# Sixteen stores of solved systems leave the scalar engine's instruction stream and stand between weight panels on SyncE

## The chip, the cores and the metric

The kernel runs on the 8 cores of one Trainium2 chip, one launch, no traffic between cores. The metric is the device time in microseconds of the slowest core. Names of engines are those of the profile: PE (matmul), PEld (its weight loads), DVE (vector), ACT (scalar), POOL (GpSimd), SP (SyncE). A letter q behind a name (ACTq, SPq) is that engine's instruction sequencer, which issues DMAs and waits on semaphores.

## What is computed

One layer of a hybrid decoder. One input projection feeds a latent attention branch (16 heads) and an RWKV-7 branch (16 heads of 64 by 64 state); both are gated, projected, merged and projected again. There is a prompt of 512 tokens and 8 sample sequences of 8 tokens with a paged cache of 4096 past tokens. The step of the reference that matters here is the recurrence, token by token:

```python
def step(S, inp):
    r_t, d_t, k_t, v_t, kk_t, a_t = inp
    Sk = jnp.einsum('bhij,bhj->bhi', S, kk_t)
    S = S * d_t[:, :, None, :] - Sk[..., None] * (kk_t * a_t)[:, :, None, :] + v_t[..., None] * k_t[:, :, None, :]
    return S, jnp.einsum('bhij,bhj->bhi', S, r_t)
```

The kernel takes it in chunks of 64 tokens. Inside a chunk the steps form a unit triangular system for each head and chunk, which is inverted once; then one matrix product per chunk takes the place of 64 steps.

## The kernel before, in words

Each core owns 64 prompt tokens and one sample sequence. Heads go in 8 pairs. The program is a list of stages, and each stage adds its part to each engine's own instruction stream; engines meet at semaphores alone.

- `front` and `pairs` normalise the input, project it, and build for each head pair the triangular systems, which SP stores to scratch in DRAM (`rec_a`).
- POOL inverts the systems by forward substitution, 63 steps of a multiply (line 951) and an add (line 953), in two batches of four head pairs. The first batch lies in `at1` and `NT[0]`; when it is inverted, POOL raises the semaphore `solved1` (line 923). Then it clears the second batch's space (line 1033), issues six indirect gathers of the paged cache (line 1050), and inverts the second batch.
- `solved_to_scratch` (lines 959 to 965) stores one inverted batch to scratch (`rec_n`) with 16 DMAs: 2 halves `e`, 4 head pairs `p`, 2 heads `h`. Each moves 8 x 32 rows of 64 numbers, 64 KB in 256 pieces of 256 bytes. For the first batch ACT issues them (line 1408), behind a wait on `solved1` and ahead of the sigmoid of line 1410. For the second POOL does (line 1063). POOL loads the inverses back much later, when the chain over the chunks begins; it then waits for all of these stores (semaphore `nt1_out`, line 1071).
- `attention` runs meanwhile on PE, ACT and DVE. Its weights come in panels of 1 MB through a ring of 4 slots (`M.ring`). SP issues panel n when panel n - 4 has been used (lines 1131 to 1139). Panels 24 to 27 hold the gate `za`, 28 to 30 the query expansion (line 1160), 31 the key expansion (line 1167), 32 and 33 the first half of the gate `zb` (line 974), 34 a transposed key expansion (line 1196).

On PE the order around the change is: the `za` tiles, the query expansion (three groups, one for each of panels 28, 29 and 30), the key expansion of the sample (line 1167), sums of squares (line 1171), the first `zb` tile, a broadcast of the query norms (line 1180), the second `zb` tile, the rotation (line 1184), two more `zb` tiles, the absorbed query (lines 1196 and 1199), then the transposes of the cached keys (line 1206) and the scores of the samples.

PE's line 1206 writes the bank in which the first `zb` tiles stand, so it waits for `zb_ok` (line 1204). DVE gives that at line 1532, after ACT's sigmoid of line 1410. ACT's stream is in order, so the sigmoid stands behind the 16 stores of line 1408:

```python
        act.wait_ge(M.solved1, 1)
        solved_to_scratch(M, act, 0, M.nt1_out)
        used(act, M, N_ZB + 1)
        a.activation(zb[:, 0:4, :], tiles(bank[5]), ACT.Sigmoid).then_inc(zb_sig, 1)
```

Of the kernel before, what the change touches and what calls it, by code (L numbers as in the profile page):

```python
# [60 lines left out]
SLOTS, PAN = 4, 2048  # L61
# [4 lines left out]
N_ZA, N_UQ, N_UK, N_ZB, N_UKT, N_ZB2, N_GA, N_UV, N_UK2 = 24, 28, 31, 32, 34, 35, 37, 41, 42  # L66
# [46 lines left out]
def used(e, M, n):  # L113

    e.wait_ge(M.panel_used, n + 1)
# [813 lines left out]
BATCH = NP // 2  # L929
# [26 lines left out]
    return done + 2 * (n - 1)  # L956


def solved_to_scratch(M, queue, b, signal):

    for e in range(2):
        for p in range(BATCH):
            for h in range(2):
                first, rows = e * RH + p * 2 * NC + h, h * RH
                queue.dma_start(M.rec_n[0:NC, rows + e:rows + RH:2, b * BATCH + p, rows:rows + RH], M.NT[b][first:first + 2 * NC - 1:2]).then_inc(signal, 16)  # L965
# [56 lines left out]
def solver(nc, I, M):  # L1022
# [7 lines left out]
    def _(pool):  # L1030
# [30 lines left out]
        pool.wait_ge(step, done)  # L1061
        pool.wait_ge(M.mp_sb, 4)
        solved_to_scratch(M, pool, 1, M.nt_out)
        for h in range(2):
            pool.dma_start(M.rec_n[NC, h * RH:h * RH + TD, :, h * RH:h * RH + TD].rearrange("j p t -> p j t"), NTs[h:H:2, :, :]).then_inc(M.nt_out, 16)
# [10 lines left out]
def attention(nc, I, O, M):  # L1076
# [52 lines left out]
    @block.sync  # L1129
    def _(sp):  # L1130
        for n in range(N_ZA + SLOTS, N_PA + 2):
            if n == N_PA:
                sp.wait_ge(kinv_ok, NP)
                sp.wait_ge(mx_ok, 1)
                sp.dma_start(O["kinvs"], kinvs[0:TD, :]).then_inc(M.kinv_out, 16)
                for h in range(2):
                    sp.dma_start(O["kinv"][h:h + 1], kinv[h * RH:h * RH + 1, :, SEQ - OWN:SEQ]).then_inc(M.kinv_out, 16)
            used(sp, M, n - SLOTS)
            sp.dma_start(M.ring[:, n % SLOTS, :], I["panels"][n]).then_inc(M.panel_in[n % SLOTS], 16)

    @block.tensor
    def _(pe):
# [239 lines left out]
    def _(act):  # L1382
# [22 lines left out]
        a.activation(rq[0:H, :], bank[7][0:H, 0:NW], ACT.Sqrt, bias=M.eps[0:H, 0:1], scale=1.0 / QK).then_inc(rq_rt, 1)  # L1405

        act.wait_ge(M.solved1, 1)
        solved_to_scratch(M, act, 0, M.nt1_out)
        used(act, M, N_ZB + 1)
        a.activation(zb[:, 0:4, :], tiles(bank[5]), ACT.Sigmoid).then_inc(zb_sig, 1)  # L1410

# [575 lines left out]
def build(nc, I, O):  # L1987
    M = Shared()
    with ExitStack() as whole:
# [32 lines left out]
        M.work = sb("work", WORK)  # L2022
        solver_inputs(nc, I, M)
        attention(nc, I, O, M)
        solver(nc, I, M)
        M.obT, M.m = M.za, M.oaT
# [152 lines left out]
```

## Time and profile before

| | us |
|---|---|
| median of 3 runs (lowest, highest) | 828.54 (826.23, 829.28) |
| profiled execution, first to last instruction of its slowest core (core 7) | 828.7 |
| the same on the other cores | 814.6 to 825.6 |
| busy on core 7: PE, PEld, DVE, POOL, ACT | 709.3, 620.0, 380.1, 304.6, 251.8 |

For the profiled execution no time is listed beside its span. The span lies inside the three runs, 0.2 us above their median, so what lies around it is too small to be told here. Times in what follows count from the span's start on core 7. DMA queue q1 is SP's, q10 is ACT's, q0 is POOL's.

### The profile page before, as it was taken

To read this page: it belongs to the slowest core of one execution; us is meant where nothing else is said; L and a number is where in the kernel's file an instruction comes from. 1 tells how busy PE (TensorE), PEld (TensorE's weight loads), DVE (VectorE), ACT (ScalarE), POOL (GpSimd) and SP (SyncE) were. 2 spreads that over 40 slices of the span, in tenths; PEclk is the share of its full clock that TensorE was granted. 3 is DMA by queue.
4 is the path that set the end of the run, shared out by engine and by line. 5 is a ranking of instruction groups with operands and counts; after the bars stand their busy time and mean duration, and the time that the engine had idled before them with its cause. 6 is when DMAs were issued, how large, how long until landed. Compare 5 with 4: busy or idle time off the path is not lost.

```text
span 828.7 us, 12938 instructions; the slowest of 8 cores (814.6 to 828.7 us)
## 1 busy us (share of the span) xinstructions
PE 709.3 (86%) x4282; PEld 620.0 (75%) x4282; DVE 380.1 (46%) x787; ACT 251.8 (30%) x577; POOL 304.6 (37%) x402
## 2 busy tenths in 40 slices
PE   2699778999999997693999968598989998998997
PEld 1478577889898986582899958498964657987997
DVE  0530453637273638659272223137407865154421
ACT  1322353545445453260453210212206133111000
POOL 5050000000000078888100877888881062234100
PEclk9869898988888888796788866598989999999999
DMA  8799920533143723421136799402600498879673
GB/s 258 230 302 347 318 102 18 164 86 114 36 119 81 191 65 107 86 88 35 27 113 166 258 281 330 120 2 102 203 2 0 146 307 290 262 233 315 198 216 112
DMA packets 84624, 133.22 MB, mean 161 GB/s; under 512 B 53080, under 2 KB 65008, under 8 KB 75344
## 3 DMA queue, kind: packets, MB, share of 16 engines
q1 hardware_dynamic: 72448, 101.68, 40.0%
q0 software_dynamic: 6352, 24.49, 9.6%
q10 hardware_dynamic: 5760, 6.24, 3.0%
q8 instruction: 36, 0.59, 0.3%
q14 instruction: 28, 0.23, 0.1%
HBM read 102.85 MB, written 29.51 MB: 160 GB/s over the span
## 4 chain that ended last, share of the span: by engine, by line
PE 64%; DVE 13%; DMA 6%; ACTq 5%; ACT 5%; issue 4%; DVEq 2%; SPq 0%
PE bank L430 15%; PE bank L974 9%; PE bank L522 5%; ACTq L965 5%; PE bank L537 5%; DMA ring<-in_panels 3%; PE bank L472 2%; PE bank L438 2%; PE bank L1283 2%; PE bank L1234 2%; PE bank L1259 2%; PE bank L1299 2%; PE bank L1805 2%; DVE pa_rn L798 2%; DMA work<-rec_w 1%
## 5 line engine op out<-in xcount | busy, mean ns | idle before, releaser
L430 PE MATMUL bank<-hT,ring 128*128 128x260 f32 (+1 forms) x752 | 168.7, 389 | 0.6 <-ACT pa_sa L623 0.6
L430 PEld LDWEIGHTS bank<-hT,ring 128*128 128x128 f32 x752 | 142.5, 209 | 22.1 <-issue 1.3
L953 POOL TENSOR_TENSOR NT<-NT,solver_tmp 128x462 f32<-128x462 f32 (+46 forms) x126 | 118.9, 944 | 18.1
L951 POOL TENSOR_TENSOR solver_tmp<-at,NT 128x462 f32<-128x462 f32 (+46 forms) x63 | 54.3, 862 | 80.0 <-issue 57.1
L974 PEld LDWEIGHTS bank<-hT,ring 128*128 128x128 f32 x512 | 68.0, 219 | 5.9 <-issue 5.9
L974 PE MATMUL bank<-hT,ring 128*128 128x96 f32 x512 | 68.6, 303 | 4.2 <-DMA ring<-in_panels 4.2
L908 POOL DMA_DIRECT2D at<-rec_a x2 | 1.1, 534 | 175.7 <-DMA rec_b<-pa_bT 175.5
L951 POOL TENSOR_TENSOR solver_tmp<-AT,NT 128x462 f32<-128x462 f32 (+46 forms) x63 | 51.1, 811 | 9.0
L522 PE MATMUL bank<-pa_zI,pa_bdK 128*128 128x192 f32 x144 | 31.3, 372 | 10.1 <-DVE pa_akT L857 10.1
L522 PEld LDWEIGHTS bank<-pa_zI,pa_bdK 128*128 128x128 f32 x144 | 28.4, 222 | 13.0 <-issue 12.2
L503 PE MATMUL bank<-pa_rkp,cst 128*128 128x96 f32 x16 | 4.4, 368 | 34.2 <-DVE pa_rkp L840 34.2
L1783 POOL TENSOR_TENSOR work<-work,dec 128x256 f32<-128x256 f32 x18 | 12.1, 670 | 56.2 <-DVE work L1905 34.1
L798 DVE RECIPROCAL pa_rn<-pa_rn 128x521 f32<-128x521 f32 x8 | 27.3, 3416 | 8.4 <-ACT pa_rn L652 8.4
L771 DVE COPY pa_pxk<-vec 128x1 f32<-128x1 f32 x8 | 1.2, 154 | 64.4 <-ACT pa_tk L597 64.4
L503 PEld LDWEIGHTS bank<-pa_rkp,cst 128*128 128x128 f32 x16 | 3.3, 255 | 34.8 <-issue 34.8
L522 PE MATMUL bank<-pa_zI,pa_bdB 128*128 128x192 f32 x144 | 28.5, 360 | 0.0
L522 PEld LDWEIGHTS bank<-pa_zI,pa_bdB 128*128 128x128 f32 x144 | 27.5, 214 | 0.6
L1592 DVE RECIPROCAL work<-work 128x512 f32<-128x512 f32 x8 | 26.7, 3338 | 1.6 <-ACT work L1446 1.6
L1905 DVE SCALAR_TENSOR_TENSOR work<-bank,dec,work 128x64 f32<-128x64 f32 x72 | 15.5, 278 | 25.1 <-PE bank L1813 24.8
L965 POOL DMA_DIRECT2D rec_n<-NT x16 | 10.6, 674 | 43.8 <-ACT at L1463 43.8
L472 PE MATMUL bank<-pa_la,pa_wlo 128*128 128x260 f32 (+1 forms) x64 | 23.5, 531 | 2.4 <-ACT at L614 2.4
L974 PE MATMUL bank<-at,ring 128*128 128x96 f32 x224 | 25.5, 275 | 0.0
(377 smaller groups left out, 1441.6 us busy)
## 6 DMA issues: line engine op xcount, KB each, us to landing
ring<-in_panels SPq DMA_DIRECT2D x63, 1024.0 KB, 8.2
rec_z<-NT POOLq DMA_DIRECT2D x9, 512.0 KB, 28.1
rec_n<-NT POOLq DMA_DIRECT2D x9, 512.0 KB, 30.6
rec_b<-pa_bT SPq DMA_DIRECT2D x8, 576.0 KB
work<-rec_z SPq DMA_DIRECT2D x8, 512.0 KB, 6.5
work<-rec_b SPq DMA_DIRECT2D x8, 512.0 KB, 7.3
rec_z<-pa_zI SPq DMA_DIRECT2D x16, 144.0 KB, 4.4
rec_v<-pa_akV SPq DMA_DIRECT2D x8, 288.0 KB, 4.3
```

The source lines that it names most:

```text
L430: last = mm(out, w[:, k, :], hT[:, k, cols], start=(k == 0), stop=(k == KT - 1))
L438: last = mm(bank[n][:, 0:HT], w[:, k, n // 2 * P:(n // 2 + 1) * P], hT[:, k, F[n % 2]], start=(k == 0), stop=(k == KT - 1))
L472: last = mm(bank[2 * n + h][:, 0:FS[h].stop - FS[h].start], wlo[:, n, i * P:(i + 1) * P], la[:, FS[h]], start=True, stop=True)
L522: last = mm(b[:, a * 192:(a + 1) * 192], (bdB if kind == "B" else bdK)[par][:, c, :], zI[:, c, :], start=True, stop=True)
L537: last = mm(b[:, a * 96:(a + 1) * 96], lhs, rhs, start=True, stop=True)
L798: v.reciprocal(rn[:, :], rn[:, :])
L951: q.tensor_tensor(t, bc(A[lanes, s, s + 1:n], m, 1), bc(N[lanes, 0:m, s], w, 2), ALU.mult).then_inc(step, 1)
L953: q.tensor_tensor(N[lanes, 0:m, s + 1:n], N[lanes, 0:m, s + 1:n], t, ALU.add).then_inc(step, 1)
L965: queue.dma_start(M.rec_n[0:NC, rows + e:rows + RH:2, b * BATCH + p, rows:rows + RH], M.NT[b][first:first + 2 * NC - 1:2]).then_inc(signal ...
L974: last = nc.tensor.matmul(banks[n // 4][:, (n % 4) * NW:(n % 4 + 1) * NW], w[:, k, (n % 2) * P:(n % 2 + 1) * P], rhs[:, k, :], start=(k == ...
L1234: mm(out, kvT[m % 2][:, (2 * a + r) * P:(2 * a + r + 1) * P], qlT[:, r, :], start=(r == 0), stop=False)
L1592: v.reciprocal(kinv[:, p, :], kinv[:, p, :]).then_inc(kinv_ok, 1)
```

## The change

The 16 stores of the first batch leave ACT's stream. SP issues them, four behind each of the panels 28, 29, 30 and 31: those of head pair 0 behind panel 28, and so on. ACT keeps its wait on `solved1`. Ahead of each four SP now waits on `solved1` too. Bytes, pieces, destination and the semaphore that they raise stay as they were.

```diff
-def solved_to_scratch(M, queue, b, signal):
+def solved_to_scratch(M, queue, b, signal, pairs=range(BATCH)):
     for e in range(2):
-        for p in range(BATCH):
+        for p in pairs:
...
             used(sp, M, n - SLOTS)
             sp.dma_start(M.ring[:, n % SLOTS, :], I["panels"][n]).then_inc(M.panel_in[n % SLOTS], 16)
+            if n - N_ZA - SLOTS < BATCH:
+                sp.wait_ge(M.solved1, 1)
+                solved_to_scratch(M, sp, 0, M.nt1_out, [n - N_ZA - SLOTS])
...
         act.wait_ge(M.solved1, 1)
-        solved_to_scratch(M, act, 0, M.nt1_out)
         used(act, M, N_ZB + 1)
```

SP's stream at the start of `attention`, where line 1139 is a weight panel and line 965 a store, before and with the change as one piece of difference:

```order
 L361 DMA rec_o<-pa_oV 256x1x64
 L1129 UNCONDITIONAL_BRANCH
-L1139 DMA ring<-in_panels 128x2048 x23
+L1139 DMA ring<-in_panels 128x2048
+L965 DMA rec_n<-NT 8x32x64 x4
+L1139 DMA ring<-in_panels 128x2048
+L965 DMA rec_n<-NT 8x32x64 x4
+L1139 DMA ring<-in_panels 128x2048
+L965 DMA rec_n<-NT 8x32x64 x4
+L1139 DMA ring<-in_panels 128x2048
+L965 DMA rec_n<-NT 8x32x64 x4
+L1139 DMA ring<-in_panels 128x2048 x19
```

The 23 panels in a row have become one panel (28), four stores, one panel (29), four stores, one (30), four, one (31), four, and 19 panels (32 to 50).

ACT's stream at the same place, before; line 1405 is the root of the query norms, line 1410 the sigmoid of `zb`:

```order
L1403 ACTIVATE work<-bank,vec 128x384
L1405 ACTIVATE work<-bank,eps 16x96 [waits p_presets]
L965 DMA rec_n<-NT 8x32x64 [waits p_solved1]
L965 DMA rec_n<-NT 8x32x64 x15
L1410 ACTIVATE at<-bank 128x384 [waits panel_used]
```

And with the change, where the same two instructions stand on lines 1408 and 1412:

```order
L1406 ACTIVATE work<-bank,vec 128x384
L1408 ACTIVATE work<-bank,eps 16x96 [waits p_presets]
L1412 ACTIVATE at<-bank 128x384 [waits p_solved1,panel_used]
```

The sigmoid now follows the root directly and carries the wait on `solved1` itself.

## Rows read from the trace of the kernel before

**Rows 1.** The page: shares of the chain that ended last, by engine.
```profile
PE 64%; DVE 13%; DMA 6%; ACTq 5%; ACT 5%; issue 4%; DVEq 2%; SPq 0%
```

**Rows 2.** The chain in order of time, 450 to 600: start us, us, what.
```profile
490.21 13.69 ACTq L965
503.94 13.36 ACTq L965
...
531.31 0.57 DVE at L1532
```

**Rows 3.** Timeline of PE: start, us, line, operands, count, idle before and its releaser.
```profile
469.11 9.78 PE L1160 MATMUL bank<-work,ring 128*128 128x96 f32 x72
481.08 4.36 PE L1167 MATMUL bank<-ring,c_lat 128*8 128x512 f32 x8 [2.19 <-DMA ring<-in_panels]
485.27 2.54 PE L1171 MATMUL bank<-work,cst 128*16 128x96 f32 x24
491.97 3.70 PE L974 MATMUL bank<-hT,ring 128*128 128x96 f32 x16 [4.16 <-DMA ring<-in_panels]
495.60 5.43 PE L1180 MATMUL bank<-work 16*128 16x96 f32 x24
...
519.86 1.90 PE L1199 MATMUL bank<-work 128*128 128x32 f32 x8
532.01 1.94 PE L1206 MATMUL bank<-cst,work 128*128 128x128 f32 x8 [10.25 <-DVE at L1532]
```

**Rows 4.** Timeline of POOL: end of the first batch, first and last of six gathers.
```profile
483.04 1.81 POOL L1033 MEMSET NT<- 128x2048 f32 x1 [0.20 <-POOL NT L953]
...
488.11 1.12 POOL L1050 DMA_INDIRECT work<-in_cache_kpe,idx  x1 [0.86 <-issue]
...
495.43 0.94 POOL L1050 DMA_INDIRECT work<-in_cache_kv,idx  x1 [0.27 <-issue]
```

**Rows 5.** Line 1139, panel 29 alone: issue time in ns, start, landing.
```profile
L1139 SPq DMA_DIRECT2D ring<-in_panels x1: 352/352/352, 460.0 to 460.0; - x1
DMA to landing us min/median/max: 8.4/8.4/8.4
```

**Rows 6.** Line 1139, panel 34 alone.
```profile
L1139 SPq DMA_DIRECT2D ring<-in_panels x1: 328/328/328, 479.0 to 479.0; - x1
DMA to landing us min/median/max: 19.7/19.7/19.7
```

**Rows 7.** Line 1139, all its 25 panels: ns min/median/max, first and last start.
```profile
L1139 SPq DMA_DIRECT2D ring<-in_panels x25: 327/328/383, 455.8 to 669.2; - x25
DMA to landing us min/median/max: 4.7/8.4/19.7
```

**Rows 8.** Line 965, both batches: issue ns min/median/max, first and last start.
```profile
L965 ACTq DMA_DIRECT2D rec_n<-NT x16: 650/738/13694, 488.0 to 528.7; - x16
L965 POOL DMA_DIRECT2D rec_n<-NT x16: 661/663/792, 670.3 to 680.2; - x16
```

**Rows 9.** DMA queues in 500 to 505: packets, MB, share of 16 engines.
```profile
q0 software_dynamic: 177, 1.33, 81.8%
...
q10 hardware_dynamic: 88, 0.02, 2.0%
```

**Rows 10.** DMA queues in 525 to 530, ACT's queue.
```profile
q10 hardware_dynamic: 2262, 0.56, 49.5%
```

**Rows 11.** DMA in 460 to 465, all queues together.
```profile
DMA packets 696, 1.90 MB, mean 380 GB/s; under 512 B 308, under 2 KB 309, under 8 KB 532
```

**Rows 12.** DMA queues in 480 to 540, the gathers' queue.
```profile
q0 software_dynamic: 800, 4.98, 24.8%
```

**Rows 13.** Line 1050, all six gathers.
```profile
DMA to landing us min/median/max: 9.5/15.8/25.3
```

**Rows 14.** Windows: busy PE, PEld, DVE, ACT, POOL, then granted clock, DMA share, GB/s.
```profile
484.00:486.00 2.00, 2.00 (x11) 0.94 (x10) 0.00 (x0) 0.00 (x0) 1.61 (x7) 0.81 1.05 233
...
504.00:506.00 2.00, 2.00 (x8) 1.39 (x7) 0.00 (x0) 0.00 (x0) 1.50 (x4) 0.50 0.93 308
```

## The prediction

> **What bounds the kernel now.** I read the page's chain first. PE holds 64% of it and ACT's sequencer 5% [rows 1], which is odd for an engine that only issues DMAs there. The chain in order of time shows where: two of the 16 stores of line 965 hold ACT for 13.69 and 13.36 us, and only after the last store does the chain go to ACT's sigmoid, to DVE's line 1532 and to PE [rows 2]. Without such a hold a store takes 0.65 us to issue; all 16 stand between 488.0 and 529.3 [rows 8]. PE's timeline gives the price: line 1199 ends at 521.76, line 1206 starts at 532.01, and its last 10.25 us are idle and end with DVE's line 1532 [rows 3]. So **10.25 us** is all that ACT's relief can give at this place, since PE's own work fills the time up to 521.76. I found no other wait in the trace that these stores end.
>
> Then I read what the stores meet on SP. They can't be issued before the first batch is inverted, which is at 483.0, where POOL goes on to line 1033 [rows 4]. SP issued panel 29 at 460.0 [rows 5]. PE takes line 1160 from 469.11 for 9.78 us, three groups of 3.26 us, so it needs panel 29 at 472.4, panel 30 at 475.6 and panel 31 (line 1167) from 478.9 on, where it waited 2.19 us already [rows 3].
>
> **The change part by part.** *Removed from ACT:* 16 issues. The sigmoid of line 1410 then runs as soon as its panel is used; ACT's wait on `solved1` (483.0) is over before ACT gets there (488.0). Gain: 10.25 us, if nothing else is late at line 1206.
>
> *Added to SP:* a wait until 483.0 behind panel 28, and all later panels are queued behind it. Four stores at 0.66 us [rows 8] put panel 29 at 485.7, which is 25.7 us later than before. Its landing I bound by 4.7 us, the best of all 25 panels [rows 7], and by its own 8.4 [rows 5]; the middle gives **492**, because four stores are ahead of it in SP's queue. PE stands still from 472.4 to 492.
>
> *Panels 30 and 31 behind more stores.* Each four stores are 1024 pieces, and each panel 1.05 MB, in one queue. Beside them POOL's six gathers start, issued from 488.1 to 495.4 [rows 4]. They don't move: POOL's part is as before. The gathers have 4.98 MB in 800 packets [rows 12]. At 1.33 MB in 5 us for 81.8% of the DMA engines [rows 9] they need 15.3 us alone; from 490, with about 2 us for the rest of panel 29, they end at 507. While they run, small pieces pass at half their packet count, 88 beside 177 [rows 9]: some 400 of the 1024 stores of head pair 1. The other 624 go at 2262 in 5 us [rows 10], 1.4 us, to 508.4. Panel 30 then needs 2.8 us at 1.90 MB in 5 us [rows 11] and 1.9 us more to land (4.7 less 2.8): **513.1**. Four stores (1024 pieces, 2.3 us), panel 31 (2.8) and the landing put that one at **518.2**, and panel 32 in the same way at 523.3.
>
> The Trainium skill (DMA: Bandwidth & Descriptors, section Queues, rings and completion order) says that a DMA engine takes turns between queues packet by packet. By that rule alone the turn is one for one, 800 pieces pass beside the gathers, and the sum is 0.9 us lower, 850.5. The trace shows one for two in the count, so 400 is what I use. The same page (section Why a DMA increments its semaphore by 16 and not by 1) says that a transfer is spread over the largest number of engines up to 16 that divides the slowest dimensions of both sides, which is 8 for a store of 8 x 32 x 64. With the stores on half of the engines one for one there is one for two in all, and the trace agrees: ACT's queue alone fills 49.5%.
>
> *PE from there.* Group 3 of line 1160 takes 3.26 us at a granted clock of 0.81 (a mean between the two levels, 1.2 and 2.4 GHz) and 5.3 at 0.50 (1.2 GHz) [rows 3, 14]. Before, the clock was 0.50 in 504 to 506, after PE had been idle ahead of 491.97; with a far longer idle ahead I take 0.50 for this group. It runs from 513.1 to 518.4, and line 1167 starts at 518.4 (before: 481.08). From it to line 1206, in the durations of [rows 3]: 6.74 us for lines 1167 and 1171, 3.7 for the first `zb` tile (panel 32 is there in time), and 26.16 from the start of line 1180 to the end of line 1199, together 36.6. No 4.16 us for panel 32 and no 10.25 for ACT is in it. Two corrections by clock stand against each other: at 0.50 lines 1167 and 1171 cost up to 4.2 us more; at 0.81 instead of 0.50 the `zb` tiles and line 1180 (12.8 us) cost up to 4.9 less. I take half of each, 0.3 us less. Line 1206 starts at 518.4 + 36.6 - 0.3 = **554.7**, 22.7 us later than before.
>
> *After it:* nothing gives this back. The panels from 35 on are issued as PE uses their slots, so they move with PE. POOL stands idle before its own 16 stores, so the second batch has time to spare; the first batch is read back after that, so when its stores land costs nothing.
>
> **Sum:** 828.7 + 22.7 = 851.4 against the profiled execution; the median of the runs is 828.54, so **851**. In parts: 10.25 gained at line 1206, the two panel waits of 2.19 and 4.16 gone as such, and in their place line 1167 starts 39.5 us after 478.9, when PE was ready for it before.
>
> The bounds: below, no gather in the way and panels that land in 8.4 us (rival A). Above, gathers that last as long as before: the last one landed 25.3 us after 495.43 [rows 4, 13], 520.7, so its bytes ended near 518.8 instead of 507, and everything is 11.8 us later: 863.
>
> **The rivals.**
>
> *A, not slower: panels come quickly.* If each panel lands 8.4 us after its issue [rows 5], issues being 3.0 us apart (four stores and a panel), panel 30 is there at 497.1 and 31 at 500.1. Line 1167 starts at 502.4 after two groups; with the clock at 0.81 the way to line 1206 is 31.7 (36.6 less 4.9), so 534.1: 830.8. With 4.7 us [rows 7] it is 825 to 829. The turning point is line 1167 at 500.3; earlier than that, the 10.25 us win. For it: in 460 to 465 a panel did land so with another queue beside it. Against: panel 34 took 19.7 us [rows 6], and 800 packets of gathers fall into just this time. It also lands the stores as if they weighed nothing.
>
> *B, slower, but panels don't queue behind stores:* the stores take their turns apart from the panels, and each panel needs the 19.7 us of the loaded stretch [rows 6]. Panel 30, issued at 488.7, is there at 508.4, panel 31 at 511.4, line 1167 at 513.7: line 1206 at 550.0, time 846.7. For it: panels and gathers did share like that. Against: ACT's stores held each other up for 13 us [rows 2], so pieces wait in line in their queue. The Trainium skill (DMA: Bandwidth & Descriptors, section Queues, rings and completion order) says that each DMA engine consumes one queue's descriptors in order; by that rule B can't be and 851 stands, but no run here shows a panel behind stores.
>
> *C, slower still:* SP is held in its issues as ACT was (13.69 us) or the gathers last until 519; panels 31 and 32 are late by that: 863.
>
> *That the change does not do what it says:* line 1206 could find another late partner. The keys that it reads come with the first gather, issued at 488.1 and landed at the least 9.5 us later [rows 4, 13], long before 550. I give this nothing.
>
> **How the numbers follow.** My forecast, queueing behind stores and gathers, has 0.65; B 0.18, C 0.10, A 0.07. All but A are slower by over 0.5%, that is 4.1 us and about what a measurement of this kernel can tell from no change. A is split into 0.05 for within that and 0.02 for faster. So slower 0.93, same 0.05, faster 0.02. The range takes in B and the forecast with its clock terms, reaches to C, and leaves most of A out: 836 to 864.
>
> **What the profile after would show.** ACT's sequencer leaves the chain and SP's stores or DMA of `ring` take its place. PE waits for panel 29 at line 1160, from 472 to about 492, and again for panel 30, until about 513. SP issues its first store at 483 and panel 29 near 486. Line 1206 no longer waits for line 1532, or for a microsecond at most. Line 1167 starts near 518, line 1206 near 555, and from there all runs as before, 23 us later. I am wrong if line 1167 starts before 500, if panel 30 lands while the gathers still move, or if the stretch behind line 1206 becomes shorter.

## The result

The change makes the kernel slower: 852.72 us (852.01 to 857.50) against 827.69 (825.47 to 829.28), a ratio of 1.032 (interval 1.030 to 1.035). The profiled execution is the longest of its five: 856.0 us on core 7, 838.5 to 850.9 on the others. Of the experiments below, medians and ratios leave out the executions in which one die ran at a lower granted clock, and the profiled execution of e7, which is one of these, is read only up to the transposes.

The profile after shows where the time goes. The page's chain that ended last, by engine:

```profile
PE 50%; DVE 19%; ACT 8%; issue 7%; DMA 6%; SPq 4%; POOL 3%; DVEq 3%; POOLq 0%; ACTq 0%
```

ACT's sequencer had 5% [rows 1] and has nothing left; SP's has 4%. The timeline of SP (start, us, line, count):

```profile
480.52 2.91 SPq L965 DMA_DIRECT2D rec_n<-NT  x4
483.54 0.53 SPq L1139 DMA_DIRECT2D ring<-in_panels  x1
484.16 3.27 SPq L965 DMA_DIRECT2D rec_n<-NT  x4
487.54 2.93 SPq L1139 DMA_DIRECT2D ring<-in_panels  x1
490.56 17.30 SPq L965 DMA_DIRECT2D rec_n<-NT  x4
507.96 2.17 SPq L1139 DMA_DIRECT2D ring<-in_panels  x1
```

SP's first store goes when POOL ends the first inversion, and panel 29 is issued at 483.54, where it was at 460.0 [rows 5]. POOL's side of it, the end of the inversion and the first and last gather, and what all gathers took to land:

```profile
480.55 1.81 POOL L1033 MEMSET NT<- 128x2048 f32 x1 [0.20 <-POOL NT L953]
...
485.62 1.12 POOL L1050 DMA_INDIRECT work<-in_cache_kpe,idx  x1 [0.86 <-issue]
...
491.91 0.94 POOL L1050 DMA_INDIRECT work<-in_cache_kv,idx  x1 [0.27 <-issue]
```

```profile
DMA to landing us min/median/max: 7.0/11.7/17.3
```

The timeline of PE; line 1163 is the query expansion, 1170 the key expansion, 1174 the sums of squares, 1199 and 1202 the absorbed query, 1209 the transposes of the cached keys (before: 1160, 1167, 1196, 1206):

```profile
463.68 2.84 PE L1163 MATMUL bank<-work,ring 128*128 128x96 f32 x24
490.67 5.41 PE L1163 MATMUL bank<-work,ring 128*128 128x96 f32 x24 [24.15 <-DMA ring<-in_panels]
510.33 4.82 PE L1163 MATMUL bank<-work,ring 128*128 128x96 f32 x24 [14.25 <-DMA ring<-in_panels]
516.87 3.59 PE L1170 MATMUL bank<-ring,c_lat 128*8 128x512 f32 x8 [1.71 <-DMA ring<-in_panels]
520.30 2.14 PE L1174 MATMUL bank<-work,cst 128*16 128x96 f32 x24
...
545.09 6.98 PE L1199 MATMUL bank<-work,ring 128*128 128x16 f32 x32 [6.79 <-DVE BDp L1529]
551.91 1.90 PE L1202 MATMUL bank<-work 128*128 128x32 f32 x8
553.62 1.95 PE L1209 MATMUL bank<-cst,work 128*128 128x128 f32 x8
```

In [rows 3] PE waited 2.19 and 4.16 us for panels and 10.25 us ahead of the transposes, for DVE's line 1532, which stands behind ACT's sigmoid. Now the transposes start without a wait, and 24.15, 14.25 and 1.71 us are spent on panels 29, 30 and 31. Panel 30, issued at 487.54, is a view of its own:

```profile
L1139 SPq DMA_DIRECT2D ring<-in_panels x1: 2926/2926/2926, 487.5 to 487.5; - x1
DMA to landing us min/median/max: 22.7/22.7/22.7
```

It lands at 510.2; the last gather landed at 491.91 + 17.3 = 509.2. The queues (packets, MB, share of the 16 DMA engines) in 495 to 500, and behind that in 500 to 505:

```profile
q0 software_dynamic: 143, 1.02, 64.7%
q1 hardware_dynamic: 136, 0.61, 36.5%
...
q0 software_dynamic: 189, 1.39, 90.0%
q1 hardware_dynamic: 116, 0.14, 8.7%
```

In the first stretch SP's queue moves 0.61 MB, more than half of the panel's 1.05 MB, beside the gathers. In the second it moves 116 packets with 0.14 MB, most of them pieces of stores, and the gathers hold 90% of the DMA engines. The trace's packet records put numbers to it: 96 of the panel's 128 packets of 8 KB had moved by 503.5, none moved from there to 506, and the last 32 went from 506 to 510, when the 1024 store pieces ahead of the panel were through (by their count at 505.4). So the stores held the last quarter of the panel and not all of it, and a panel is of use only when it is whole.

Since cores differ, all kernels are also compared by their means over the eight cores, counted from the end of the core's first inversion (POOL's memset of line 1033). All columns are us; e5 repeats e4, and e7, whose cores fall into two kinds, comes further below:

| kernel | first inversion ends | key expansion starts after it | transposes start after it | from there to the end |
|---|---|---|---|---|
| before | 478.6 | -0.4 | 46.6 | 296.6 |
| with the change | 475.8 | 35.7 | 73.7 | 297.4 |
| e1, wait behind panel 28, stores behind 34 | 475.6 | 14.1 | 48.9 | 296.7 |
| e2, the change, gathers later | 478.2 | 20.3 | 50.8 | 296.6 |
| e3, wait and stores behind panel 34 | 475.9 | 0.7 | 34.0 | 296.8 |
| e4, POOL issues the stores | 475.8 | 1.2 | 33.2 | 297.6 |
| e6, ACT issues them later | 474.2 | 1.1 | 36.1 | 296.3 |
| e8, two stores behind each panel | 477.5 | 31.7 | 70.1 | 297.6 |

The last column hardly moves: what the kernels differ in lies between the end of the first inversion and the transposes.

### The profile page after: what moved, and what is told of

Read it like the earlier page. It is cut to its first block, busy times and chain, and to the rows that moved or that the text cites. A ratio compares the mean times of both kernels' runs of the same rounds, so it can differ in the third digit from the quotient of the medians.

```text
span 856.0 us, 12942 instructions; the slowest of 8 cores (838.5 to 856.0 us)
## 1 busy us (share of the span) xinstructions
PE 683.3 (80%) x4282; PEld 594.8 (69%) x4282; DVE 386.7 (45%) x787; ACT 250.8 (29%) x577; POOL 304.3 (36%) x402
## 4 chain that ended last, share of the span: by engine, by line
PE 50%; DVE 19%; ACT 8%; issue 7%; DMA 6%; SPq 4%; POOL 3%; DVEq 3%; POOLq 0%; ACTq 0%
PE bank L430 9%; PE bank L974 8%; PE bank L522 4%; DVE pa_rn L798 3%; DMA ring<-in_panels 3%; SPq L965 3%; PE bank L438 2%; PE bank L472 2%; PE bank L1286 2%; PE bank L1237 2%; PE bank L1262 2%; DMA work<-rec_o 2%; PE bank L1302 2%; POOL NT L953 1%; POOL solver_tmp L951 1%
## 5 line engine op out<-in xcount | busy, mean ns | idle before, releaser
L430 PE MATMUL bank<-hT,ring 128*128 128x260 f32 (+1 forms) x752 | 155.6, 366 | 0.6 <-ACT pa_sa L623 0.6
L430 PEld LDWEIGHTS bank<-hT,ring 128*128 128x128 f32 x752 | 132.9, 196 | 19.2 <-issue 1.3
L974 PEld LDWEIGHTS bank<-hT,ring 128*128 128x128 f32 x512 | 63.0, 205 | 1.9 <-issue 1.9
L974 PE MATMUL bank<-hT,ring 128*128 128x96 f32 x512 | 63.5, 288 | 0.2 <-DMA ring<-in_panels 0.2
L1163 PE MATMUL bank<-work,ring 128*128 128x96 f32 x72 | 13.1, 363 | 38.4 <-DMA ring<-in_panels 38.4
L1163 PEld LDWEIGHTS bank<-work,ring 128*128 128x128 f32 x72 | 12.6, 276 | 38.7 <-issue 38.7
L522 PEld LDWEIGHTS bank<-pa_zI,pa_bdK 128*128 128x128 f32 x144 | 27.6, 216 | 14.1 <-issue 13.2
L472 PE MATMUL bank<-pa_la,pa_wlo 128*128 128x260 f32 (+1 forms) x64 | 26.6, 589 | 2.4 <-ACT at L614 2.4
L1594 DVE RECIPROCAL work<-work 128x512 f32<-128x512 f32 x8 | 26.7, 3340 | 1.6 <-ACT work L1448 1.6
```

The costliest lines, as they stand in the source:

```text
L430: last = mm(out, w[:, k, :], hT[:, k, cols], start=(k == 0), stop=(k == KT - 1))
L472: last = mm(bank[2 * n + h][:, 0:FS[h].stop - FS[h].start], wlo[:, n, i * P:(i + 1) * P], la[:, FS[h]], start=True, stop=True)
L522: last = mm(b[:, a * 192:(a + 1) * 192], (bdB if kind == "B" else bdK)[par][:, c, :], zI[:, c, :], start=True, stop=True)
L974: last = nc.tensor.matmul(banks[n // 4][:, (n % 4) * NW:(n % 4 + 1) * NW], w[:, k, (n % 2) * P:(n % 2 + 1) * P], rhs[:, k, :], start=(k == ...
L1163: last = mm(bank[4 + g][:, i * NW:(i + 1) * NW], w[:, k, i * P:(i + 1) * P], qan[:, k, :], start=(k == 0), stop=(k == 2))
L1594: v.reciprocal(kinv[:, p, :], kinv[:, p, :]).then_inc(kinv_ok, 1)
```

## Experiments: which part of the change costs what

My theory was that the change has one gain (ACT is free) and two costs: panels 29 to 31 are released late, and they stand behind stores whose pieces take turns with the gathers.

**e1: the wait alone.** SP waits behind panel 28 as in the change, but no store stands ahead of a panel that is needed soon:

```diff
-            if n - N_ZA - SLOTS < BATCH:
-                sp.wait_ge(M.solved1, 1)
-                solved_to_scratch(M, sp, 0, M.nt1_out, [n - N_ZA - SLOTS])
+            if n == N_ZA + SLOTS:
+                sp.wait_ge(M.solved1, 1)
+            if n == N_UKT:
+                solved_to_scratch(M, sp, 0, M.nt1_out)
```

> SyncE still waits for the inverted systems behind panel 28, but all 16 stores stand behind panel 34. Times are counted from the end of the first inversion (POOL's line 1033) on the same core; before, the key expansion (line 1167) starts at -2 and the transposes of the cached keys (line 1206) at 44 to 50; with the change at 34 to 37 and 70 to 78. My theory (two costs: panels 29 to 31 are released late, and they stand in one queue behind stores that wait beside the gathers): the three panels land about 6, 9 and 12 us after the release, the key expansion starts near 16 and the transposes near 52; time 831 to 836, so the wait alone costs 4 to 8 us over the kernel before, and the queueing some 20. Rival 1 (the late release is the whole cost, what stands ahead in the queue is nothing): as the changed kernel, 850 to 855. Rival 2 (DMA engines are loaded then, panels take 19.7 us wherever the stores stand): key expansion near 25, transposes near 61, 841 to 845.

Measured: 829.1 us, ratio 1.004 (1.000 to 1.007). The key expansion starts 14.1 us after the inversion (expected 16), the transposes 48.9 (52). SP and PE on core 7, two timelines:

```profile
476.46 14.20 SPq L1139 DMA_DIRECT2D ring<-in_panels  x6
490.71 28.44 SPq L965 DMA_DIRECT2D rec_n<-NT  x16
```

```profile
481.32 8.93 PE L1164 MATMUL bank<-work,ring 128*128 128x96 f32 x48 [15.39 <-DMA ring<-in_panels]
```

One wait of 15.39 us is left in place of three; panels 30 and 31 come in time behind 29. SP is still held for 28 us by the stores, and nobody waits for it there. Rivals 1 and 2 are out. The time is 2 us below what I expected: the late release is nearly paid for by the scalar engine's relief. Panel 34, issued at 490.3 beside the gathers with no store ahead of it, took 14.4 us to land.

**e2: the change without gathers beside the stores.** Ahead of its gathers POOL waits until the key expansion has used its panel:

```diff
+        used(pool, M, N_UK)
         gather(M.kpeg.rearrange("p k d -> p (k d)"), rows("cache_kpe", 32), 2, M.kpe_in)
```

> The change as it is, but POOL issues its six gathers only when the key expansion has used panel 31. The stores then meet no gathers. My theory: 1024 stores take 2.3 us and a panel 2.8 us, so panels 29, 30 and 31 land near 10, 15 and 20 us after the first inversion, the key expansion starts near 20 (36 with the change) and the transposes near 56 (74); time 833 to 840, if the gathers issued 20 us later are not late themselves. Rival 1 (the gathers are innocent, the stores or SyncE's issues hold the panels): key expansion at 34 to 37, time as the changed kernel or above. Rival 2 (the gathers or the second inversion come late then): key expansion near 20, but a new idle time of PE at the cached keys, or of POOL's 70 us of slack nothing left; time 845 or more.

Measured: 834.08 us, ratio 1.007 (1.003 to 1.011). PE on core 7:

```profile
491.19 10.36 PE L1164 MATMUL bank<-work,ring 128*128 128x96 f32 x48 [20.31 <-DMA ring<-in_panels]
502.30 3.59 PE L1171 MATMUL bank<-ring,c_lat 128*8 128x512 f32 x8 [0.74 <-DMA ring<-in_panels]
```

Same stores, same places, same wait, and the 14.25 us ahead of panel 30 are gone. The key expansion starts at 20.3, as expected; the transposes at 50.8, 5 us better than expected. It takes the gathers beside the stores to hold panel 30; issued later, they make PE wait nowhere up to the transposes, and the last column of the table is as before.

**e3: the stores behind panel 34, the wait there too.**

```diff
-            if n - N_ZA - SLOTS < BATCH:
+            if n == N_UKT:
                 sp.wait_ge(M.solved1, 1)
-                solved_to_scratch(M, sp, 0, M.nt1_out, [n - N_ZA - SLOTS])
+                solved_to_scratch(M, sp, 0, M.nt1_out)
```

> SyncE issues all 16 stores behind panel 34, and waits for the inverted systems only there; panels 29 to 34 are issued as in the kernel before. My theory: panels 29 to 34 come as before, the scalar engine is free, so the wait of 10.25 us at the transposes goes: key expansion at -4 to 3, transposes at 35 to 40 (44 to 50 before); time 816 to 821, faster than before by about 9 us. Panel 35 and those behind it are issued late, but they are used only after the scores. Rival 1 (the stores are as bad on SyncE wherever they stand): panel 35 or 36 becomes late and PE waits behind the scores, time 826 or more. Rival 2 (the scalar engine's stores were hidden anyway, another partner is late): transposes at 44 to 50, time 825 to 830.

Measured: 818.7 us, ratio 0.991 (0.987 to 0.994): faster than the kernel before, if by 1% only. The transposes start at 34.0. SP on core 7 is held for 30 us, where ACT was for 41 [rows 8], but the panels that stand behind are used late:

```profile
473.98 29.87 SPq L965 DMA_DIRECT2D rec_n<-NT  x16
503.96 58.77 SPq L1139 DMA_DIRECT2D ring<-in_panels  x10
```

**e4 and e5: POOL issues them.** They stand behind its gathers and ahead of the second inversion, and SP issues panels alone:

```diff
+        solved_to_scratch(M, pool, 0, M.nt1_out)
         pool.wait_ge(a_in, 48)
...
-            if n - N_ZA - SLOTS < BATCH:
-                sp.wait_ge(M.solved1, 1)
-                solved_to_scratch(M, sp, 0, M.nt1_out, [n - N_ZA - SLOTS])
```

> POOL issues the 16 stores itself, behind its gathers and ahead of the second inversion; SyncE's panels are as before, the scalar engine is free. My theory: the second inversion is later by 16 issues of 0.66 us, 10.6 us, of 43.8 us of slack; the scalar engine's hold goes; transposes at 35 to 40 after the first inversion, time 816 to 821. Rival 1 (POOL's queue is held as the scalar engine's was, so that the second inversion is later by 40 us and the chain waits for it): time 830 or more. Rival 2 (the hold on the scalar engine was hidden anyway): 825 to 830.

Measured: 814.38 us, ratio 0.986 (0.980 to 0.992), a little better than expected. All 32 stores of POOL, both batches, on core 7:

```profile
L965 POOL DMA_DIRECT2D rec_n<-NT x32: 661/661/767, 489.4 to 662.6; - x32
...
  ACT at L1463: 22.4, 1
```

Not one issue is held (767 ns at most), and of the 43.8 us that POOL stood idle ahead of its stores of the second batch in the kernel before, 22.4 are left. A longer comparison of the same kernel:

> The version in which POOL issues the 16 stores, once more and longer, beside the kernel before: my theory says transposes of the cached keys near 33 us after the first inversion as in the first run of it (before: 44 to 50), time 812 to 819, ratio 0.98 to 0.99. If the first run was a favourable draw, 819 to 824.

Measured: 816.41 us, ratio 0.985 (0.981 to 0.990); the first run was no favourable draw.

**e6: ACT issues them, but later.** Behind the sigmoids of line 1437 in place of line 1408:

> The stores stay on the scalar engine, but behind the two sigmoids of the gate ga (line 1437), some 70 us later, where no gather moves and the engine waits for PE. My theory (it was the place in the stream and the traffic beside it that held the scalar engine, not the engine): each store takes 0.65 us, 10.6 us in all, beside PE's 66 matmuls of line 1259; transposes at 32 to 38 after the first inversion, time 814 to 820. Rival (stores hold whatever engine's stream they stand in for 40 us): a new idle time of PE ahead of line 1264, time 826 or more.

Measured: 816.35 us, ratio 0.985 (0.980 to 0.991).

```profile
L965 ACTq DMA_DIRECT2D rec_n<-NT x16: 650/656/1867, 567.6 to 580.5; - x16
```

On the same engine the same stores take 13 us in place of 41, and POOL's queue, that of the gathers, moves nothing in those 13 us. So what costs time is not that ACT or SP issues the stores but the place: beside the gathers, ahead of something urgent.

**e7 and e8: fewer stores ahead of each panel,** one behind each of 16 panels (e7, shown here), and two behind each of 8 (e8, with `2 * BATCH`). The helper's new parameter `one` picks the stores of one panel:

```diff
-            if n - N_ZA - SLOTS < BATCH:
+            if n - N_ZA - SLOTS < 4 * BATCH:
                 sp.wait_ge(M.solved1, 1)
-                solved_to_scratch(M, sp, 0, M.nt1_out, [n - N_ZA - SLOTS])
+                solved_to_scratch(M, sp, 0, M.nt1_out, one=n - N_ZA - SLOTS)
```

> The change with two stores behind each of 8 panels (28 to 35). My theory (as for one each: 512 pieces are 64 on each of half of the DMA engines, more than the gathers' packets that are left, so panel 30 still comes behind the end of the gathers): key expansion at 30 to 35, nearly as with four each (35.7); transposes at 66 to 72, time 842 to 850. Rival (the price goes by the number of stores ahead): key expansion near 25, transposes near 61, time 837 to 841.

Measured for two: 851.12 us, ratio 1.028 (1.021 to 1.036), 1 us above the expected range. The key expansion starts at 31.7, inside my 30 to 35; the rival's 25 is out. But I had the wrong panel. PE on core 7:

```profile
488.96 5.41 PE L1165 MATMUL bank<-work,ring 128*128 128x96 f32 x24 [19.15 <-DMA ring<-in_panels]
494.75 4.99 PE L1165 MATMUL bank<-work,ring 128*128 128x96 f32 x24 [0.38 <-DMA ring<-in_panels]
512.97 5.19 PE L1172 MATMUL bank<-ring,c_lat 128*8 128x512 f32 x8 [13.23 <-DMA ring<-in_panels]
```

Panel 30 slips through, and panel 31 is held in its place.

> The change with one store, not four, behind each of 16 panels (28 to 43). It tells apart what sets the price of stores ahead of panels. My theory (each piece in SyncE's queue waits for a turn beside the gathers, 256 pieces being 32 on each of half of the DMA engines, the gathers 50 packets on each): panel 29 near 7 us after the first inversion, panel 30 near 12, panel 31 near 24 behind pieces that take turns with gathers; key expansion at 22 to 28, transposes at 57 to 64, time 833 to 842. Rival (the price goes by the number of stores ahead: 14.1 without any, 35.7 with four each): key expansion at 18 to 20, time 830 to 834.

Measured for one: 847.0 us, ratio 1.024 (1.018 to 1.029), 5 us above the expected range. The key expansion starts at 14 to 15 us on four cores and at 28 to 29 on the other four; neither my 22 to 28 nor the rival's 18 to 20 says that. PE on core 0, of the first kind:

```profile
490.77 3.59 PE L1172 MATMUL bank<-ring,c_lat 128*8 128x512 f32 x8 [0.59 <-DMA ring<-in_panels]
508.46 3.70 PE L976 MATMUL bank<-hT,ring 128*128 128x96 f32 x16 [12.11 <-DMA ring<-in_panels]
```

There panel 31 slips through and panel 32 is held; the transposes start at 64.8 on that core and at 64.4 on core 5, where panel 31 was held. The queues of core 0 show what holds panel 32, in 490 to 500 and behind that in 500 to 507:

```profile
q0 software_dynamic: 375, 2.34, 70.9%
q1 hardware_dynamic: 372, 0.96, 29.3%
...
q0 software_dynamic: 172, 1.26, 56.5%
q1 hardware_dynamic: 144, 0.96, 42.4%
```

By the packet records the 256 pieces of the one store ahead of panel 32 pass from 489.7 to 500.7, some 23 in a us; the 256 of the core's first store, before any gather, had passed within 0.9 us. When they are through, panels move on beside the gathers, and panel 32 lands at 508.3, where the last gather lands only at 515.2. Of the 16 landing marks that the trace has for this panel, eight come by 494.3 and eight from 507.1 on; panel 31 of e8 on core 7 comes in two halves as well, eight by 500.2 and eight from 511.4 on. That fits stores that move on half of the DMA engines and delay at most that half of a panel, but the trace does not name the engine of a packet, so this stays an inference.

So the price does not simply go by the number of stores ahead of one panel. Beside the gathers even one store's pieces take 11 us, each panel that stands behind such pieces waits for them, and PE needs the panels in turn.

## Why the prediction came out right, and where by luck

Forecast 851 (836 to 864), measured 852.72; of the cases, the first. Step by step, counted from the end of the first inversion on core 7 (483.0 in the forecast, 480.55 in the profile after):

| step | forecast | measured |
|---|---|---|
| panel 29 issued | 2.7 | 3.0 |
| PE starts on panel 29 | 9.0 | 10.1 |
| PE starts on panel 30 | 30.1 | 29.8 |
| key expansion starts | 35.4 | 36.3 |
| transposes start | 71.7 | 73.1 |

- *What held.* Panels stand behind stores, and stores go slowly beside the gathers. Both are needed: without gathers beside the stores (e2) the key expansion starts at 20.3 and not at 35.7, and without stores ahead of the panels (e1) at 14.1, though there the panels also go out before the gathers.
- *The gain.* The scalar engine's hold went, and the transposes start without a wait. I priced it at the 10.25 us of core 7; over the eight cores e3 shows 46.6 - 34.0 = 12.6.
- *The costs,* by the table's means: the late release 48.9 - 34.0 = 14.9 (e1 and e3), stores ahead of the panels 50.8 - 48.9 = 1.9 (e2 and e1), the gathers beside them 73.7 - 50.8 = 22.9 (the change and e2, where the gathers also move). With the gain, 14.9 + 1.9 + 22.9 - 12.6 = 27.1, which is 73.7 - 46.6, as it must be for differences along one row of runs. The 1.9 is not the price of the stores alone, since e2's gathers are late as well: at the key expansion the same two runs lie 20.3 - 14.1 = 6.2 apart. My sum said 22.7 for core 7, which has 24.1 in the two profiles. The times are 25.0 apart; the first inversion ended 2.8 us sooner in the profile after, at a spot that the change does not touch, and no run says why.
- *Rivals A and B.* A (quick panels) fell with panel 30's 22.7 us. B (panels don't queue behind stores) fell with e7 and e8: panels behind stores land in two halves 11 to 13 us apart, and in e7 the second half moves when the pieces of the store ahead have passed, while the gathers still move. Panel 34 of e1, beside gathers with no store ahead, landed whole in 14.4 us.
- *Rival C* was there too, and I had given its hold too little weight. SP was held for up to 14.82 us at one store on core 7, so panel 31 was issued only at 507.96. There PE waited only 1.71 us for it, behind panel 30. On cores 4 and 6 it was otherwise: panel 30 landed at 498.2 and 496.3, while gathers still moved (until 501.8 and 504.4), which was one of my signs of being wrong. What kept the key expansion there was the hold: SP issued panel 31 at 498.65 and 500.77, and PE waited 3.39 and 7.80 us for it. SP and PE on core 6:

```profile
492.06 8.60 SPq L965 DMA_DIRECT2D rec_n<-NT  x1
500.77 0.70 SPq L1139 DMA_DIRECT2D ring<-in_panels  x1
...
509.09 6.13 PE L1170 MATMUL bank<-ring,c_lat 128*8 128x512 f32 x8 [7.80 <-DMA ring<-in_panels]
```

  Order in the queue and hold in issue lead to nearly the same start of the key expansion (33.6 to 36.8 on the eight cores), and in the change no run separates them. In e7 and e8 the held panels had been issued before SP was held, so there it is the order in the queue.
- *Panel 30 within 0.3 us is luck.* I had stores pass the gathers one for two; in 490 to 492 SP's queue moved 328 packets beside 156 of the gathers, and only later was it nearer to one for two (116 beside 189 in 500 to 505), so neither one for two nor one for one held throughout. I had the gathers end 24.0 us after the inversion; by their last landing, less the same 1.9 us, it was 26.7. And I had the whole panel wait behind the stores, where three quarters of it had moved by then. The errors cancel.
- *Where else I was off.* My clock terms were too careful. The granted clock was 0.50 (the level of 1.2 GHz) for the third group, as assumed, and 1.00 (2.4 GHz) by 516 to 518, right behind it, so lines 1170 and 1174 took 5.6 us and not 6.7 to 10.9. Against that, DVE's part between the rotation and line 1199 became longer, a step I had carried over from before (the last section tells what goes with it): its four copies of line 1529 took 4.00 us and those of line 1527 before 2.62, and PE waited 6.79 us where it had waited 2.27. These two errors nearly cancel as well, which is luck again.
- *"From there all runs as before, 23 us later"* holds for the mean (297.4 against 296.6), not for core 7 of the profile (302.4 against 296.7), which lost 5.7 us more: 3.7 of them are longer waits for panels (lines 1356 and 1963, 5.5 us in all, before 1.8).

## What to carry to other kernels

Before moving DMA issues off a stalled engine, ask what will stand behind them in the new queue, and which bulk transfer moves in just those microseconds. Here the same 16 stores cost 25 us ahead of urgent panels and save 8 to 12 us, by the ratios, in the three other places tried: behind the last urgent panel, on POOL, or later on ACT. A wait in the queue that feeds the weights is paid by everything behind it, even where the waiting instruction itself is in no hurry.

## What the runs showed of the hardware that I had not expected

- POOL's stores were never held in issue (0.661 us median, 0.767 at most) in the very stretch where ACT's and SP's stores stood up to 13.7 and 14.8 us. They stood behind POOL's own gathers, and those of the first batch landed 21.9 to 24.0 us after their issue.
- One store of 256 pieces ahead of a panel is enough: beside the gathers its pieces took 11 us, and PE waited 12.11 us for the panel behind it (e7, core 0).
- DVE's four copies ahead of the absorbed query go by the width of POOL's operations beside them. On core 7 they took 1.48 us in e4 beside POOL operations of 62 or 63 columns, 1.89 in e3 (120 to 177), 2.46 in e6 and 2.62 before (224 to 275), 3.22 in e1 (384 to 392), 3.77 in e8 (480 to 492) and 4.00 with the change (480 to 507). POOL's second inversion starts with narrow operations and goes on to wide ones, so a delay of PE and DVE against POOL costs some more by itself. That the width is the reason is argued; no run changes it alone.
